# Two-block transformer on one core: layer norms with an early shift and spread sums, and reciprocal roots as exp(-ln/2)

## The edit

- In both layer norms the provisional mean ("shift") is now the mean of the first two tiles (256 channels), taken after block 0, instead of that of the first twelve after block 5. Each later block is shifted, added and squared as it comes. The partial sum and the partial squares of blocks 0 to 6 are summed over the partitions by four matmuls started in the background of block 7, and `finish` has four matmuls left instead of ten.
- The reciprocal root is `Exp(-0.5 * Ln(v))` on ScalarE instead of `Sqrt` there and a reciprocal on VectorE. The same is done in the five RMS norms (`rstd`) and in the small norm of `gmlp`, where it is one column.
- The rest of the mean is subtracted on VectorE for the first four pairs while ScalarE makes the root. The multiplication with the root and the gain is one operation per tile, and the bias goes to ScalarE (`Identity`, or into the low part's operation).
- The two halves of `modulated_ffn` are staggered (`MODULATED` instead of `FED`): the high part of the next pair precedes the low part of this one.
- The last store is cut in five pieces instead of four, the last two of two tiles.
- Activation tables are loaded ahead by name where the new functions come up.

```diff
@@ -1081,39 +1081,42 @@
...
-    def shift(N):
-        bk = banks.next()
-        wait_empty(bk)
-        t.wait_ge(s["nadd"], 6 * N + 6)
-        t.matmul(bk.ap[:, 0:256], ones, m.nbufs[0][:, 0:256], start=True, stop=False)
-        t.matmul(bk.ap[:, 0:256], ones, m.nbufs[0][:, 256:512], start=False, stop=True).then_inc(bk.full, 1)
+    def over_partitions_of(bk, part, start, stop):
+        for k in range(2):
+            done = t.matmul(bk.ap[:, 0:256], ones, part[:, k * S:k * S + S], start=start and k == 0, stop=stop and k == 1,
+                            skip_group_check=True)
+        return done
...
+        g0 = num.block
         def beside(b):
             yield
-            if b == 5:
-                shift(N)
+            if b == 0:
+                bk = banks.next()
+                wait_empty(bk)
+                evacuated(g0)
+                over_partitions_of(bk, m.X[:, 0:512], True, True).then_inc(bk.full, 1)
+            if b == 6:
+                yield
+                yield
+                num.norm = banks.next(), banks.next()
+                t.wait_ge(s["nadd"], 5 * N + 5)
+                t.wait_ge(s["nsqa"], 6 * N + 6)
+                for bk, part in zip(num.norm, (m.nbufs[0], m.nbufs[3])):
+                    wait_empty(bk)
+                    over_partitions_of(bk, part, True, False)
         return beside
...
     def finish(N):
-        bk = banks.next()
-        wait_empty(bk)
+        total, squares = num.norm
         t.wait_ge(s["nsh"], 8 * N + 8)
-        for i in range(2):
-            for k in range(2):
-                kt = 12 + 2 * i + k
-                done = t.matmul(bk.ap[:, 0:256], ones, m.X[:, kt * S:kt * S + S], start=i == k == 0, stop=i == k == 1)
-        done.then_inc(bk.full, 1)
-        bk = banks.next()
-        wait_empty(bk)
-        t.wait_ge(s["nsqa"], 5 * N + 5)
+        over_partitions_of(total, m.X[:, 7 * 512:8 * 512], False, True).then_inc(total.full, 1)
         t.wait_ge(s["nsq"], 8 * N + 8)
-        for i, part in enumerate((m.nbufs[3], m.nbufs[1], m.nbufs[2])):
-            for k in range(2):
-                done = t.matmul(bk.ap[:, 0:256], ones, part[:, k * S:k * S + S], start=i == k == 0, stop=i == 2 and k == 1)
-        done.then_inc(bk.full, 1)
+        over_partitions_of(squares, m.nbufs[1], False, True).then_inc(squares.full, 1)
@@ -1219,9 +1222,16 @@
...
     def rstd(r, columns=False):
         bk = banks.next()
+        a.wait_ge(bk.full, bk.filled)
+        a.activation(m.RS[:, 256:512], bk.ap[:, 0:256], ACT.Ln, scale=1.0 / D, bias=m.par("eps6")).then_inc(bk.empty, 1)
         a.wait_ge(bk.empty, bk.n)
-        a.activation(m.RS[:, 512:768], m.RS[:, 256:512], ACT.Sqrt).then_inc(s["rs_a"], 1)
+        if r == 4:
+            a.wait_ge(s["ur"], 32)
+        elif r > 0:
+            a.wait_ge(s["rdy"], READY[("ksw", "xk", "xq")[r - 1]])
+        a.activation(m.RS[:, 0:256], m.RS[:, 256:512], ACT.Exp, scale=-0.5).then_inc(s["rs"], 1)
         yield
@@ -1811,51 +1825,68 @@
...
-    def squares(N, p):
+    def square_of(N, p):
+        if p >= 3:
+            a.wait_ge(s["nsqa"], 6 * N + p - 2)
+        a.wait_ge(s["nsh"], 8 * N + p + 1)
         out = m.nbufs[3] if p == 0 else m.nbufs[1 + (p - 1) % 2]
-        if p >= 3:
-            a.wait_ge(s["nsqa"], 5 * N + p - 2)
-        a.wait_ge(s["nsh"], 8 * N + p + 1)
         a.activation(out, m.X[:, 512 * p:512 * p + 512], ACT.Square).then_inc(s["nsq"], 1)
...
         def evac(b, g):
-            if b >= 6:
-                a.wait_ge(s["nsqa"], 5 * N + 11 - b)
-                a.wait_ge(s["nsh"], 8 * N + b + 1)
-                a.activation(m.nbufs[b - 5], m.X[:, 512 * b:512 * b + 512], ACT.Square).then_inc(s["nsq"], 1)
-            yield
-            if b == 5:
+            if b == 7:
+                square_of(N, 7)
+                return
+            yield
+            if b == 0:
                 bk = banks.next()
+                yield
                 a.wait_ge(bk.full, bk.filled)
-                a.activation(m.RS[:, 0:256], bk.ap[:, 0:256], ACT.Copy, scale=1.0 / 1536).then_inc(bk.empty, 1)
-                yield
-                for p in range(0, 6, 2):
-                    squares(N, p)
-                    squares(N, p + 1)
-                    yield
+                a.activation(m.RS[:, 0:256], bk.ap[:, 0:256], ACT.Copy, scale=1.0 / 256).then_inc(bk.empty, 1)
+                yield
+            square_of(N, b)
+            if b == 6:
+                yield
+                yield
+                num.norm = banks.next(), banks.next()
         return evac
...
     def finish(N):
-        banks.next()
-        banks.next()
-        a.wait_ge(s["nrs_v"], 3 * N + 2)
-        a.activation(m.RS[:, 512:768], m.RS[:, 512:768], ACT.Sqrt).then_inc(s["nrs_a"], 1)
+        total, squares = num.norm
+        w = m.RS[:, 512:768]
+        a.wait_ge(total.empty, total.n)
+        a.activation(w, m.RS[:, 256:512], ACT.Square).then_inc(s["nrs_a"], 1)
+        a.wait_ge(squares.empty, squares.n)
+        a.activation(w, w, ACT.Ln, bias=m.par("eps5")).then_inc(s["nrs_a"], 1)
+        a.wait_ge(s["nrs_a"], 3 * N + 2)
+        a.activation(m.RS[:, 0:256], w, ACT.Exp, scale=-0.5).then_inc(s["nrs_a"], 1)
     def out2():
+        a.preload_act_table_set("natural_log_exp_and_others")
         yield from gemm(8, 4, normed(0))
...
         a.wait_ge(s["used"], num.last_of_a)
-        for pairs in FED:
-            for p in pairs:
-                a.wait_ge(s["fm"], p + 1)
-                a.activation(m.AH[:, 512 * p:512 * p + 512], m.nbufs[4 + p % 2], ACT.Copy).then_inc(s["fh2"], 1)
-            yield
-        yield from idle(8)
+        for step in MODULATED:
+            for p, low in step:
+                if not low:
+                    a.wait_ge(s["fm"], p + 1)
+                    for k in range(2):
+                        kt = 2 * p + k
+                        r = a.activation(m.AH[:, kt * S:kt * S + S], m.nbufs[4 + p % 2][:, k * S:k * S + S], ACT.Identity,
+                                         bias=m.BS[:, kt:kt + 1])
+                    r.then_inc(s["fh2"], 1)
+            yield
+        for kt in range(16):
+            x = m.X[:, kt * S:kt * S + S]
+            a.wait_ge(s["xs"], kt + 1)
+            a.activation(x, x, ACT.Identity, bias=m.BA[:, kt:kt + 1]).then_inc(s["x"], 1)
+            if kt % 2:
+                yield
@@ -1876,16 +1907,17 @@
...
     def fout(part, first, n):
+        if part == 2:
+            a.preload_act_table_set("natural_log_exp_and_others")
         yield from gemm(8, n // 4, normed(1) if part == 2 else nothing)
...
         for kt in range(16):
-            if kt % 2 == 0:
-                a.wait_ge(s["nx"], 16 + kt + 2)
+            a.wait_ge(s["xs"], 16 + kt + 1)
             x = m.X[:, kt * S:kt * S + S]
-            a.activation(x, x, ACT.Identity, scale=m.par("lnf_g", kt), bias=m.par("lnf_b", kt)).then_inc(s["fgo"], 1)
+            a.activation(x, x, ACT.Identity, bias=m.par("lnf_b", kt)).then_inc(s["fgo"], 1)
@@ -1989,12 +2021,8 @@
...
     def rstd(r, columns=False):
-        bk = banks.next()
-        v.wait_ge(bk.full, bk.filled)
-        v.tensor_scalar(RS[:, 256:512], bk.ap[:, 0:256], 1.0 / D, 1e-6, ALU.mult, ALU.add).then_inc(bk.empty, 1)
-        v.wait_ge(s["rs_a"], r + 1)
-        v.reciprocal(RS[:, 0:256], RS[:, 512:768]).then_inc(s["rs_v"], 1)
-        v.wait_ge(s["rs_v"], r + 1)
+        banks.next()
+        v.wait_ge(s["rs"], r + 1)
         yield
@@ -2746,32 +2775,31 @@
...
             evacuated(g)
-            x = m.X[:, 512 * b:512 * b + 512]
+            if b > 0:
+                less_mean(b)
+            yield
             if b == 0:
-                v.tensor_copy(m.nbufs[0], x).then_inc(s["nadd"], 1)
-            elif b < 6:
-                v.wait_ge(s["nadd"], 6 * N + b)
-                v.tensor_tensor(m.nbufs[0], m.nbufs[0], x, ALU.add).then_inc(s["nadd"], 1)
-            else:
-                less_mean(b)
-            yield
-            if b != 5:
+                bk = banks.next()
+                yield
+                yield
+                v.wait_ge(bk.empty, bk.n)
+                less_mean(0)
                 return
-            bk = banks.next()
-            yield
-            for p in range(0, 6, 2):
-                if p == 0:
-                    v.wait_ge(bk.empty, bk.n)
-                less_mean(p)
-                less_mean(p + 1)
-                for q in (p, p + 1):
-                    if q == 0:
-                        continue
-                    v.wait_ge(s["nsq"], 8 * N + q + 1)
-                    if q > 1:
-                        v.wait_ge(s["nsqa"], 5 * N + q - 1)
-                    v.tensor_tensor(acc, acc, tmps[(q - 1) % 2], ALU.add).then_inc(s["nsqa"], 1)
-                yield
+            if b == 7:
+                return
+            if b >= 2:
+                if b > 2:
+                    v.wait_ge(s["nadd"], 5 * N + b - 2)
+                v.wait_ge(s["nsh"], 8 * N + b + 1)
```

(140 more changed lines are left out.)

6 lines of the change are left out of this document (3 added, 3 removed).

## What the kernel has to compute

```python
def rms_norm(x, g):
    y = xf * lax.rsqrt(jnp.mean(xf * xf, axis=-1, keepdims=True) + EPS)      # 1e-6
    return y * g

def _layer_norm(x, gain, bias):
    mu = jnp.mean(xf, axis=-1, keepdims=True)
    var = jnp.mean(jnp.square(xf - mu), axis=-1, keepdims=True)
    y = (xf - mu) * lax.rsqrt(var + LN_EPS)                                  # 1e-5
    return y * gain + bias
...
        x = _layer_norm(DEEPNORM_ALPHA * x + gt_m * mix_lat, ln_mix_gain[layer], ln_mix_bias[layer])
        ffn_lat = _swiglu(x * (1.0 + sc_f) + sh_f, w_ffn_in[layer], w_ffn_out[layer])
        x = _layer_norm(DEEPNORM_ALPHA * x + gt_f * ffn_lat, ln_ffn_gain[layer], ln_ffn_bias[layer])
    return x
```

## Baseline

| quantity | value |
|---|---|
| time, median of 3 (lowest to highest) | 3194.3 us (3191.63 to 3194.87) |
| the profiled execution's own time, its span | 3199.43 us, 3197.8 us |
| busy share of the span, PE, DVE, ACT | 94%, 69%, 46% |
| mean granted TensorE clock | 0.971 of full speed |
| chain that ended last: PE, DVE, ACT | 73%, 15%, 5% |
| granted clock in 2396 to 2412 us, and in 3171 to 3198 us | 0.71, 0.64 |
| L1908 `RL` of one half piece, DVE | 1.23 us |
| DVE, 128x512 two-input op on `X` (L2811, L2813, L2740) | 0.69 us |
| L2787 DVE, two 128x256 `scalar_tensor_tensor` | 0.88 us |
| L2841 DVE, two 128x256 `tensor_scalar` | 0.73 us |
| ACT `Sqrt` of 128x256 (L1224, L1844) | 0.42 us |
| L1996, L2806 DVE reciprocal of 128x256 | 1.75 us, 5 and 2 times |
| one activation table load, ACT | 1.28 us |
| L1089 and L1090 PE, two fp32 sums of 256 columns inside `fout` | 3154.13 to 3155.22 us |
| PE waited for `AL` of L2846 between 2402 and 2460 us | 15.7 us in 7 waits |

### Profiler output for the unedited kernel

The page is one execution under the profiler, slowest core; times in us unless marked ns, Lnnn a source line. Parts: engine busy times, 40 slices in busy tenths (PEclk is TensorE's granted clock), DMA queues, the critical chain, the costliest instruction groups (busy, mean ns, idle before and its releaser), DMA issues.

```text
span 3197.8 us, 40247 instructions
## 1 busy us (share of the span) xinstructions
PE 3015.1 (94%) x16596; PEld 2565.2 (80%) x16596; DVE 2197.3 (69%) x2696; ACT 1458.5 (46%) x1927; POOL 8.5 (0%) x21
## 2 busy tenths in 40 slices
PE   8989898999999999989949999999998999999997
PEld 7877787888888888866837787888876888888886
DVE  6455766899898977655566666658867776555556
ACT  5434655544444445444413444544443444444444
POOL 0000000000000000000000000000000000000000
PEclk9989998999999999999979999999998999999998
DMA  6535233677777875444573554568643775555552
GB/s 252 196 132 186 104 136 125 231 260 264 254 263 257 314 268 193 170 152 152 203 282 122 183 184 162 215 223 315 234 174 138 277 271 185 193 187 190 192 185 92
DMA packets 106517, 648.60 MB, mean 203 GB/s; under 512 B 11840, under 2 KB 11840, under 8 KB 42208
## 3 DMA queue, kind: packets, MB, share of 16 engines
q1 hardware_dynamic: 99792, 621.86, 54.2%
q10 hardware_dynamic: 4608, 16.78, 1.4%
q0 software_dynamic: 1936, 7.41, 0.6%
HBM read 635.51 MB, written 10.49 MB: 202 GB/s over the span
## 4 chain that ended last, share of the span: by engine, by line
PE 73%; DVE 15%; ACT 5%; issue 3%; DMA 3%; ACTq 0%; SPq 0%; DVEq 0%
PE PS L482 39%; PE PS L483 20%; DVE RL L1908 5%; DVE G L2325 3%; PE PS L520 3%; PE PS L521 3%; PE PS L522 3%; DMA G<-in_w_ada 2%; ACT RH L1151 2%; PE PS L1010 1%; PE PS L922 1%; PE PS L720 1%; DVE G L1967 1%; ACT G L1340 1%; DVE X L2246 0%
## 5 line engine op out<-in xcount | busy, mean ns | idle before, releaser
L482 PE MATMUL PS<-A,RH 128*128 128x512 f32 x4544 | 1629.3, 402 | 44.0 <-DVE A L2846 15.7
L1908 DVE TENSOR_TENSOR RL<-RW,RH 128x1024 fp32r<-128x1024 f32 x974 | 1177.4, 1222 | 630.8 <-ACT RH L1151 627.3
L1151 ACT ACTIVATE RH<-RW 128x1024 fp32r<-128x1024 f32 x974 | 1013.2, 1054 | 750.0 <-PE PS L483 599.0
L483 PE MATMUL PS<-A,RL 128*128 128x256 f32 x4544 | 1280.8, 282 | 0.0
L482 PEld LDWEIGHTS PS<-A,RH 128*128 128x128 f32 x4544 | 864.4, 190 | 257.6 <-issue 36.5
L483 PEld LDWEIGHTS PS<-A,RL 128*128 128x128 f32 x4544 | 869.3, 191 | 3.1 <-issue 2.6
L482 PE MATMUL PS<-H,RH 128*128 128x512 f32 x2304 | 812.6, 395 | 5.3 <-DVE RL L1908 5.2
L483 PE MATMUL PS<-H,RL 128*128 128x256 f32 x2304 | 643.1, 279 | 0.0
L482 PEld LDWEIGHTS PS<-H,RH 128*128 128x128 f32 x2304 | 431.7, 187 | 110.7 <-DVE RL L1908 4.2
L483 PEld LDWEIGHTS PS<-H,RL 128*128 128x128 f32 x2304 | 431.9, 187 | 0.3
L1156 ACT ACTIVATE LT<-PS 128x512 f32<-128x512 f32 x234 | 139.0, 594 | 329.2 <-PE PS L483 329.2
(11 more groups left out here) (259 smaller groups left out, 1660.3 us busy)
## 6 DMA issues: line engine op xcount, KB each, us to landing
RW<-in_w_fin SPq DMA_DIRECT2D x88, 1024.0 KB, 4.8
G<-in_w_ada SPq DMA_DIRECT2D x160, 512.0 KB, 5.9
RW<-in_w_up SPq DMA_DIRECT2D x64, 1024.0 KB, 4.9
RW<-in_w_down SPq DMA_DIRECT2D x64, 1024.0 KB, 5.1
RW<-in_w_fout SPq DMA_DIRECT2D x44, 1024.0 KB, 4.8
RW<-in_w_v SPq DMA_DIRECT2D x32, 1024.0 KB, 4.9
RW<-in_w_bg SPq DMA_DIRECT2D x32, 1024.0 KB, 4.9
RW<-in_w_k SPq DMA_DIRECT2D x16, 1024.0 KB, 4.8
```

The lines of the kernel that those rows point to most:

```text
L482: t.matmul(bank[:, :], wh[:, k, cols], x, start=first and k == 0, stop=False, skip_group_check=True)
L483: done = t.matmul(bank[:, 0:256], wl[:, k, cols], x[:, 0, :], start=False, stop=last and k == 3, skip_group_check=True)
L1151: a.activation(m.high(x), m.slot(j)[:, x % 2 * HC:x % 2 * HC + HC], ACT.Copy).then_inc(s["hi"], 1)
L1908: v.tensor_tensor(m.low(x), m.slot(j)[:, x % 2 * HC:x % 2 * HC + HC], m.high(x).bitcast(F32), ALU.subtract).then_inc(s["lo"], 1)
```

## On the chip

Run time stayed within half a per cent, down by 0.29%.

The changed kernel takes 3185.76 us (median of 20 runs, 3178.95 to 3194.83) against 3195.22 us of the kernel before (20 runs, 3185.24 to 3200.96). The ratio is 0.9971 with a 95% interval of 0.9962 to 0.9979: 9.5 us less, where 22.5 us less were forecast (3172 us, 3163 to 3182). The profiled execution took 3189.04 us, its span is 3187.7 us.

A forecast was written before the change was run, and what follows sets the result against it. TensorE was taken to bound most of the span, except around the two layer norms, where it waits for VectorE. Gains of 6.5 (end), 14 (first norm) and 2 us (RMS norms) sum to 22.5 us: 3172 us, range 3163 to 3182.

The forecast's parts named there:

- the pairs behind the first norm come as fast as VectorE's own work allows: Behind the first layer norm: VectorE sets the pace, 3.1 to 3.8 us a pair, still above TensorE's 2.8 us.
- the rest of the program runs as before: Outside the layer and RMS norms: the sum has no term beyond 6.5, 14 and 2 us.
- The end, forecast 6.5 us less: Second layer norm to the last bias: it ends near 3188.6 us instead of 3195.1, 6.5 us gone.
- the four sums left: At the second layer norm: four sums remain, running from 3172.57 to about 3175.5 us.
- the sixteen products and four subtractions: Behind the last root: products at 0.44 us, subtractions at 0.61 us, 9.5 us; three earlier subtractions add 1 us unhidden.
- The first norm, forecast 14 us less: First layer norm stage: 6 us before the FFN and 10 us in the pairs, against 2 us of sums.
- The first matmul of the FFN: Behind the first layer norm: it starts at about 2403 us instead of 2408.96, 6 us sooner.
- Four sums in the stream of `out2`: Before the first layer norm: four sums now stand in TensorE's stream and cost 2 us.
- The ramp after it: Behind the first layer norm: the last pair comes about 21 us after the first instead of 32, 10 us less.
- new pairs need 0.9 + 0.9 + 1.2 us: Pairs behind the first norm: this time each on VectorE, from the fifth 0.7 us more, 3.1 to 3.8 us.
- The RMS norms, forecast 2 us less: Five RMS norms: each frees VectorE of 2.2 us and a late table load; TensorE waits partly, 2 us in all.
- The strongest way to the other side: In every block: shifts, squares, adds delay weights, 1.5 us TensorE wait in each of 16, giving 3203 us; slower 0.03.

## Looking back

### Why the prediction was too large: waits for ScalarE left out behind the first norm, and all else taken to stay as it was

The changed kernel took 0.9971 (0.9962 to 0.9979) of the time before, 9.5 us less, where 3172 us, 22.5 us less, was forecast. The direction was right and the time lies outside the range. **The main cause of the measured outcome:** the shortened stages of the two layer norms give some 18 us in the trace (9.7 us at the second, 8.5 us net at the first), and 7 to 11 us of the whole gain are lost again because the two constants that the change puts into `C`, the buffer of the small inputs, move all buffers behind it by 8 bytes, `H`, from which a third of the matmuls read their activations, among them. TensorE's matmuls then run more often at the slower of their paces. Undoing and doing this alone shows it: two unused columns in the kernel before make it 1.0029 (1.0012 to 1.0046), 9 us slower; the changed kernel with its constants behind all other buffers takes 0.995 (0.9936 to 0.9964), and padded to 64 bytes 0.9937 (0.992 to 0.9953), 16 to 20 us less than before, near what was forecast. Two steps of the forecast failed. One is that the pairs behind the first norm come as fast as VectorE's own work allows: its waits for ScalarE left 8.5 us net of the 14 us forecast there. The other is that the rest of the program runs as before, which put the move of the buffers at nothing.

**The end, forecast 6.5 us less.** The steps were right, the size was too small, and this made up for part of what is missing elsewhere: between the last blocks and the end of the span the trace gains 9.7 us. The forecast gave the four sums left 3 us, near the rows of the kernel before, whose sums ran at a granted clock of 0.50 and 0.71; they took 2.0 us (3171.89 to 3173.89 us) at 1.00, as the four prepared sums fall into TensorE's wait, and it sits idle for 1.51 us ahead of the last ones in place of 3.33 us. The root was there 1.65 us after the last sum (3173.89 to 3175.54 us), where 2.0 us were reckoned, and the sixteen products and four subtractions with the last bias took 9.4 us (3176.26 to 3185.64 us), 0.7 us under the reckoning. The last store, of two tiles in place of four, ends 2.1 us after the last bias in place of 2.7 us, which was not in the sum. The Trainium skill (TensorE: Matmul & The Clock Gate, "What's actually happening") has the array at 1.2 GHz when it has been idle and at 2.4 GHz when busy; the granted 0.50 behind the wait of 3.33 us and the 1.00 behind 1.51 us agree with that.

**The first norm, forecast 14 us less.** The first matmul of the FFN was to come 6 us sooner; it came 7.7 us sooner (from 2.2 us behind to 5.4 us ahead). Four sums in the stream of `out2` were to cost 2 us: they cost 1.6 us where they stand, but as the two for the shift have gone from block 5 to block 0, and other waits there are shorter, the trace loses nothing between 2254 and 2386 us (2.7 us behind, then 2.2). The ramp after it was to be 10 us shorter; it gave 5.5 us, and another 4.7 us were lost behind it. The step that failed here is "new pairs need 0.9 + 0.9 + 1.2 us": a sum of VectorE's busy times. It rests on a misreading of the old round of 5.0 us as 2.8 us of norm operations, 0.7 us of the low part (`AL`), 1.2 us of weights "and little else". The 2.8 us already hold the 0.7 us (0.69 + 0.69 + 0.74 + 0.69 us), and VectorE waits for ScalarE for 1.0 us of each round:

```profile
2421.55 0.69 DVE L2846 TENSOR_TENSOR A<-G,A 128x512 fp32r<-128x512 f32 x1 [0.70 <-ACT A L1856]
2422.49 1.23 DVE L1908 TENSOR_TENSOR RL<-RW,RH 128x1024 fp32r<-128x1024 f32 x1 [0.26 <-ACT RH L1151]
```

The staggered halves remove the first of these waits, but the second grows: the change puts new ScalarE work into a loop over two queues that both run in order. In the ramp a pair takes 3.94 us without and 4.73 us with its subtraction, not 3.1 (3.0 by its terms) and 3.8, because VectorE waits 1.13 us for the weights' high part, which stands behind ScalarE's two `Identity` operations:

```profile
2413.01 0.91 ACT L1880 ACTIVATE A<-G,SM 128x256 fp32r<-128x256 f32 x2 [2.88 <-DVE G L2875]
2413.83 1.04 ACT L1154 ACTIVATE RH<-RW 128x1024 fp32r<-128x1024 f32 x1
2417.75 0.91 ACT L1880 ACTIVATE A<-G,SM 128x256 fp32r<-128x256 f32 x2 [2.88 <-DVE G L2875]
...
2414.90 1.23 DVE L1940 TENSOR_TENSOR RL<-RW,RH 128x1024 fp32r<-128x1024 f32 x1 [1.13 <-ACT RH L1154]
```

2413.01 to 2417.75 us is one round of 4.74 us, and both engines wait in it. After the ramp the same pattern, with the bias of `X`, makes rounds of 3.55 us against TensorE's 2.8 us, until TensorE waits for 2.48 us and goes on at 2464.80 us. With the loop that adds the bias one step later on ScalarE the rounds fell to 1.9 to 2.3 us, TensorE was busy 10.00 of 10 us where it had been 7.02, and the trace gained 6.5 us there; the time went from 0.9969 (0.9954 to 0.9984) to 0.9956 (0.9941 to 0.997) of before, so that the times alone do not show the gain. For the ramp itself this was read from the trace and not tried.

**The RMS norms, forecast 2 us less.** With only these changed the kernel took 1.0023 (1.001 to 1.0035), and with only their two columns added and nothing changed 1.0029 (1.0012 to 1.0046). At equal places of the buffers the new roots thus give about 2 us, too small for these intervals. Its trace is 4.6 us ahead of the first one before at 360 us.

**What the sum left out.** It took the rest of the program to run as before. Instead TensorE's pace in stretches without any wait changed. Eight pairs of the same matmuls (the activations times the high and the low part of the weights) take close to 2.773, 2.80 or 2.827 us at a granted clock of 1.00. The excess over the fastest pace, summed, is 13.6 to 17.6 us in the three profiles of the unchanged kernel with its buffers in place or moved by 64 bytes, and 26.1 to 30.5 us in the six profiles of kernels with `H` off by 8 bytes, changed or not. The changed kernel padded to 64 bytes has 21.2 us and that with its constants at the end 15.1 us. That the shift costs time is shown by the runs; that it does so through the pace is read from the traces, where the pace accounts for 9.5 us of the 10.3 us between the first profile before and the one with two columns more, and for 13.4 of the 17.6 us to the second one before. Matmuls that read only buffers that did not move (`A`, `RH`, `RL`) slow down as well, and in these traces their pace goes with what ran ahead of them: in a stretch of `A` that follows one of `H` without a stall it was the fastest in all profiles with `H` at its old place (0.1 us of excess) and the slowest in all others (6.1 to 6.3 us), while `H` itself went from 7 to 9.3 us of excess with 8 bytes. Together that is 8 to 9 us. Behind a stall both paces occur in every kernel. Why 8 bytes in the place of `H` do this is open, and no run here shows where the time between two matmuls goes. The Trainium skill (SBUF — State Buffer, "Who interferes with whom") has TensorE and ScalarE wait for no other engine's port; no run here tests that.

**The strongest way to the other side** was that shifts, squares and adds in every block would hold the weights back. That did not occur: in the blocks of `fout` part 2, from 3100 to 3158 us, the changed kernel gains 0.5 us on the one before.

### What to carry to other kernels

Sum an engine's busy time for a loop only after following the loop round: where two engines with queues in order hand work to each other twice in a step, the step takes the chain through both, here 3.55 us where neither was busy for more than 2.1 us. Moving the dependent operation one step later in one queue opened the ring here, and TensorE's wait went. Before blaming or crediting the instructions of a change, see whether it also moved buffers; the same kernel with the new data behind all other buffers, or the old kernel with the same shift, is cheap to time, and here a difference of 0.3% could not be judged without it.

### What the runs showed of the hardware that was not expected

- TensorE's pace in an unbroken stream of the same fp32r matmul pairs (512 and 256 columns) has discrete levels, 346.7, 350.0 and 353.3 ns a pair on average, at a granted clock of 1.00 throughout. The slowest is a repeating row of 350, 361 and 349 ns, the fastest one of 347, 347 and 346 ns. The pace stays on one level for tens of microseconds, and changes at a stall or where the matmuls go over to another buffer of activations. Without a stall the pace goes with the place of the buffer read before: behind `H` it was the fastest with `H` at its old place (15 stretches of 15) and the slowest with `H` 8 or 64 bytes further (40 of 40). From one execution of the same kernel to the next the fastest pace made 99 or 150 half pieces behind 2440 us; the pace makes 3.9 us of the 7.3 us between these two spans.
- Where buffers stand changes how often each level occurs: 8 bytes cost 0.29% (two columns behind `C`) and 0.56% (two columns ahead of `H`), 64 bytes 0.07% with an interval that holds 0.
- With `H` moved by 64 bytes the middle level, which most matmuls from `H` had in all other kernels (252 to 259 half pieces; 2.80 us with `H` at its old place, 2.81 us with 8 bytes), vanished (0 and 1), and they ran at the fastest.
